# ScalarE's order in linear attention, and where the output weight of layer 1 is asked for

## The diff under test

In `linear_attention` ScalarE's list for a step changes its order. It was cast, logarithm and exponential, normalisation (all of iteration i) and then the copy of iteration i-3. It becomes logarithm and exponential, copy of iteration i-3, cast, normalisation. In `layer1` the buffer `wo` is allocated, and its transfers are asked for, ahead of GLA's projection, behind the first GLA weights; `walr`, `wq` and `wk` are allocated and asked for (heads 0 and 1) in a new function `ask_gla` just ahead. GpSimd's list within `project_gla_qk` keeps the weights of heads 2 and 3. In `layer0` the same two new functions are called one after the other.

```diff
@@ layer0
-    wo = out_proj_load(C, I["ev_out_w"][0], 12)
+    wo = out_proj_alloc(C, 12)
+    ask_out_proj(C, wo, I["ev_out_w"][0])
@@ out_proj_load becomes two functions
+def out_proj_alloc(C, nk):
     C.wo_in = C.event("wo_in", sw=True)
     C.wo_n = nk
+    return C.sbuf_r("wo", [128, nk, D], BF16)
+
+def ask_out_proj(C, wo, Wout):
+    for k in range(C.wo_n):
+        C.nc.gpsimd.dma_start(out=wo[:, k, :], in_=Wout[k * 128:(k + 1) * 128, :]).then_inc(*C.wo_in.inc())
@@ layer1
     C.release_right(1)
-    project_gla_qk(C, C.hnT)
-    wo = out_proj_load(C, I["od_out_w"][0], 16)
+    wo = out_proj_alloc(C, 16)
+    mg = C.mark()
+    ask_gla(C)
+    ask_out_proj(C, wo, I["od_out_w"][0])
+    project_gla_qk(C, C.hnT, mg)
     linear_attention(C)
@@ new
+def ask_gla(C):
+    g, Win = C.nc.gpsimd, C.I["od_in_w"][0]
+    C.walr = C.sbuf("walr", [128, KT, 16], BF16)
+    C.wq = C.sbufs("wq", 2, [128, KT, 128], BF16)
+    C.wk = C.sbufs("wk", 2, [128, KT, 128], BF16)
...
+    g.dma_start(out=C.walr[:], in_=wslice(Win, 5120, 16)).then_inc(*C.walr_in.inc())
+    for h in range(2):
+        ask_gla_head(C, h)
@@ project_gla_qk, pool()
-        nc.gpsimd.dma_start(out=walr[:], in_=wslice(Win, 5120, 16)).then_inc(*walr_in.inc())
-        for h in range(4):
-            if h >= 2:
-                nc.gpsimd.wait_ge(*k_mm.at((h - 2) * 4 + 3))
...
+        for h in range(2, 4):
+            nc.gpsimd.wait_ge(*k_mm.at((h - 2) * 4 + 3))
+            ask_gla_head(C, h)
@@ linear_attention, act()
         for step in range(N + 5):
             it = step - 2
             if 0 <= it < N:
+                mx = it % 2
+                s.wait_ge(*(agged.at(4 * it + 3) if mx == 0 else var_made.at(it // 2)))
+                s.activation(rst[it % 2][:, :, 0], mv[it % 2][:, :, 1], AF.Ln, bias=EPS).then_inc(*logged.inc())
+                s.wait_ge(*logged.at(it))
+                s.activation(rst[it % 2][:, :, 0], rst[it % 2][:, :, 0], AF.Exp, scale=-0.5).then_inc(*rooted.inc())
+            it = step - 5
+            if it >= 0:
...
+                s.wait_ge(*f_turned.at(it))
+                if b > 0 and c % 4 == 0 and mx == 0:
+                    s.wait_ge(*y_stored.at(b - 1))
+                s.copy(stg[:, mx * 8:(mx + 1) * 8, (c % 4) * 128:(c % 4 + 1) * 128], ptr[:]).then_inc(*f_copied.inc())
+            it = step - 2
+            if 0 <= it < N:
                 c, mx = it // 2, it % 2
                 s.wait_ge(*st_new.at(4 * it + 3))
                 s.wait_ge(*o_mm.at(it))
...
-                s.wait_ge(*(agged.at(4 * it + 3) if mx == 0 else var_made.at(it // 2)))
-                s.activation(rst[it % 2][:, :, 0], mv[it % 2][:, :, 1], AF.Ln, bias=EPS).then_inc(*logged.inc())
...
-            it = step - 5
-            if it >= 0:
...
-                s.copy(stg[:, mx * 8:(mx + 1) * 8, (c % 4) * 128:(c % 4 + 1) * 128], ptr[:]).then_inc(*f_copied.inc())
```

More of the change, by code:

```diff
@@ L646, in layer0 @@
     C.release(m0)
-def out_proj_load(C, Wout, nk):
-    nc = C.nc
-    wo = C.sbuf_r("wo", [128, nk, D], BF16)
+def out_proj_alloc(C, nk):
     C.wo_in = C.event("wo_in", sw=True)
     C.wo_n = nk
[L656 to L661, removed]
+    return C.sbuf_r("wo", [128, nk, D], BF16)
+def ask_out_proj(C, wo, Wout):
+    for k in range(C.wo_n):
+        C.nc.gpsimd.dma_start(out=wo[:, k, :], in_=Wout[k * 128:(k + 1) * 128, :]).then_inc(*C.wo_in.inc())
 def out_proj_run(C, F, wo, order, operand, pe_waits, sp, o_mm):
@@ L2096, in project_ret_qk, with ask_gla_head, project_gla_qk @@
     C.release(m)
-def project_gla_qk(C, hnT):
+def ask_gla(C):
[3 more added lines that the diff above has]
+    C.wk = C.sbufs("wk", 2, [128, KT, 128], BF16)
+    C.walr_in = C.event("walr_in", sw=True)
+    C.wq_in, C.wk_in = C.slots("wq_in", 2, sw=True), C.slots("wk_in", 2, sw=True)
+    g.dma_start(out=C.walr[:], in_=wslice(Win, 5120, 16)).then_inc(*C.walr_in.inc())
+    for h in range(2):
+        ask_gla_head(C, h)
+def ask_gla_head(C, h):
+    g, Win = C.nc.gpsimd, C.I["od_in_w"][0]
+    g.dma_start(out=C.wq[h % 2][:], in_=wslice(Win, 3072 + h * 128, 128)).then_inc(*C.wq_in[h % 2].inc())
+    g.dma_start(out=C.wk[h % 2][:], in_=wslice(Win, 3584 + h * 128, 128)).then_inc(*C.wk_in[h % 2].inc())
+def project_gla_qk(C, hnT, m):
     nc, I, eblast = C.nc, C.I, C.eblast
@@ L2104, in project_gla_qk @@
     v, s, t_ = nc.vector, nc.scalar, nc.tensor
-    m = C.mark()
-    walr = C.sbuf("walr", [128, KT, 16], BF16)
+    walr, wq, wk, walr_in, wq_in, wk_in = C.walr, C.wq, C.wk, C.walr_in, C.wq_in, C.wk_in
     alrT = C.sbuf("alrT", [16, L], F32)
@@ L2110, in project_gla_qk @@
     keep = C.sbuf("keep", [128, 4, 128], F32)
-    wq = C.sbufs("wq", 2, [128, KT, 128], BF16)
-    wk = C.sbufs("wk", 2, [128, KT, 128], BF16)
     pl = C.psums("pl", 2, [128, 512], F32)
@@ L2120, in project_gla_qk @@
     kstg = C.sbufs("kstg2", 2, [128, 4, 128], BF16)
-    walr_in, gate_in = C.event("walr_in", sw=True), C.event("gate_in", dma=True)
-    wq_in, wk_in = C.slots("wq_in", 2, sw=True), C.slots("wk_in", 2, sw=True)
+    gate_in = C.event("gate_in", dma=True)
     q_stored, k_stored, kst_stored = C.slots("q_stored", 3), C.slots("k_stored", 3), C.slots("kst_stored", 2)
@@ L2129, in pool @@
     def pool():
-        nc.gpsimd.dma_start(out=walr[:], in_=wslice(Win, 5120, 16)).then_inc(*walr_in.inc())
-        for h in range(4):
-            if h >= 2:
-                nc.gpsimd.wait_ge(*k_mm.at((h - 2) * 4 + 3))
-            nc.gpsimd.dma_start(out=wq[h % 2][:], in_=wslice(Win, 3072 + h * 128, 128)).then_inc(*wq_in[h % 2].inc())
-            nc.gpsimd.dma_start(out=wk[h % 2][:], in_=wslice(Win, 3584 + h * 128, 128)).then_inc(*wk_in[h % 2].inc())
+        for h in range(2, 4):
+            nc.gpsimd.wait_ge(*k_mm.at((h - 2) * 4 + 3))
+            ask_gla_head(C, h)
     def sp():
@@ L2384, in act @@
             if 0 <= it < N:
+                mx = it % 2
[5 more added lines that the diff above has]
+            if it >= 0:
+                c, mx = it // 2, it % 2
+                b = c // 4
+                s.wait_ge(*f_turned.at(it))
[4 more added lines that the diff above has]
+            if 0 <= it < N:
                 c, mx = it // 2, it % 2
@@ L2393, in act @@
                 ins.then_inc(*st_cast.inc())
-                s.wait_ge(*(agged.at(4 * it + 3) if mx == 0 else var_made.at(it // 2)))
-                s.activation(rst[it % 2][:, :, 0], mv[it % 2][:, :, 1], AF.Ln, bias=EPS).then_inc(*logged.inc())
-                s.wait_ge(*logged.at(it))
-                s.activation(rst[it % 2][:, :, 0], rst[it % 2][:, :, 0], AF.Exp, scale=-0.5).then_inc(*rooted.inc())
                 if mx == 0:
```

## The computation

```python
proj = hn @ od_in_w[i]
q_r, k_r, v_r, g_r, q_g, k_g, v_g, a_lr, g_g = split_cols(proj, ...)
y_c = retention_mixer(q_r, k_r, v_r, g_r, ret_norm_g[i])
y_d = gla_mixer(q_g, k_g, v_g, a_lr, g_g, gla_gate_w[i], gla_gate_b[i], gla_norm_g[i])
mix = jnp.concatenate([y_c, y_d], axis=-1) @ od_out_w[i]
```

## The kernel as it stood

| | |
|---|---|
| median of 3 runs | 2638.93 us (2635.82 to 2639.48) |
| the profiled execution | 2655.99 us |
| its span, slowest core | 2654.5 us (the eight cores 2616.0 to 2654.5) |
| TensorE busy | 2085.1 us, 79% |
| VectorE busy | 1059.4 us, 40% |
| ScalarE busy | 854.7 us, 32% |
| GpSimd busy | 482.9 us, 18% |

### Profiler output for the unedited kernel

The page is one execution under the profiler, slowest core; times in us unless marked ns, Lnnn a source line. Parts: engine busy times, 40 slices in busy tenths (PEclk is TensorE's granted clock), DMA queues, the critical chain, the costliest instruction groups (busy, mean ns, idle before and its releaser), DMA issues.

```text
span 2654.5 us, 33596 instructions; the slowest of 8 cores (2616.0 to 2654.5 us)
## 1 busy us (share of the span) xinstructions
PE 2085.1 (79%) x11151; PEld 1027.8 (39%) x11151; DVE 1059.4 (40%) x1784; ACT 854.7 (32%) x1693; POOL 482.9 (18%) x450
## 2 busy tenths in 40 slices
PE   3258639566669999999999985935445999999997
PEld 2123215344434444444444432413332444444443
DVE  6417648667734211131130343428570332222112
ACT  3416429533322210131143311517561121122112
POOL 0000015332200221221100134013231012112200
PEclk8578769777779999999999997967677999999987
DMA  5144340300030786887845525575746148779844
GB/s 152 18 80 87 81 72 2 57 25 19 21 58 1 72 80 65 83 74 73 98 119 123 108 65 91 88 163 155 198 123 145 38 49 79 71 73 142 83 45 96
DMA packets 469910, 217.15 MB, mean 82 GB/s; under 512 B 377408, under 2 KB 451168, under 8 KB 469616
## 3 DMA queue, kind: packets, MB, share of 16 engines
q0 software_dynamic: 320864, 96.03, 35.2%
q1 hardware_dynamic: 148880, 118.98, 15.6%
HBM read 254.10 MB, written 56.87 MB: 117 GB/s over the span
## 4 chain that ended last, share of the span: by engine, by line
PE 60%; DMA 6%; DVE 5%; issue 3%; SPq 3%; ACT 3%; POOLq 1%; POOL 1%; DVEq 0%; ACTq 0%; PEldq 0%
PE gps L406 12%; PE ups L416 12%; PE dps L437 10%; PE pv L1899 8%; PE po L692 7%; DMA Gc<-d_G 2%; PE pq L2192 1%; PE pA L2028 1%; DMA wd<-ffn_down_w 1%; POOLq L174 1%; PE pk L2197 1%; SPq L2327 1%; PE pB L2028 1%; DVE Y L1778 1%; SPq L2326 1%
## 5 line engine op out<-in xcount | busy, mean ns | idle before, releaser
L406 PE MATMUL gps<-hnT,wg 128*128 128x512 bf16 x1408 | 335.7, 382 | 4.8 <-DVEq L174 2.4
L416 PE MATMUL ups<-hnT,wu 128*128 128x512 bf16 x1408 | 334.2, 380 | 0.0
L437 PE MATMUL dps<-aT,wd 128*128 128x512 bf16 x1408 | 328.6, 393 | 3.1 <-DMA wd<-ffn_down_w 1.7
L554 DVE TENSOR_TENSOR aT<-ups,sg 128x512 bf16<-128x512 f32 x176 | 121.7, 691 | 471.2 <-PE ups L416 437.7
L499 ACT ACTIVATE sg<-gps 128x512 f32<-128x512 f32 x176 | 105.0, 597 | 543.1 <-PE gps L406 543.1
L1899 PE MATMUL pv<-wv,hnT 128*128 128x512 bf16 x1024 | 223.1, 381 | 6.7 <-POOLq L174 6.7
L437 PEld LDWEIGHTS dps<-aT,wd 128*128 128x128 bf16 x1408 | 141.0, 100 | 176.4 <-issue 56.2
L406 PEld LDWEIGHTS gps<-hnT,wg 128*128 128x128 bf16 x1408 | 138.3, 98 | 173.3 <-issue 12.2
L289 POOL DMA_DIRECT2D wg<-ffn_gate_w x88 | 77.5, 880 | 698.6 <-PE ups L416 659.4
L416 PEld LDWEIGHTS ups<-hnT,wu 128*128 128x128 bf16 x1408 | 138.1, 98 | 167.3 <-issue 5.4
L1899 PEld LDWEIGHTS pv<-wv,hnT 128*128 128x128 bf16 x1024 | 100.6, 98 | 129.1 <-issue 9.7
(11 more groups left out here) (363 smaller groups left out, 3312.8 us busy)
## 6 DMA issues: line engine op xcount, KB each, us to landing
wg<-ffn_gate_w POOLq DMA_DIRECT2D x88, 256.0 KB, 4.6
wu<-ffn_up_w POOLq DMA_DIRECT2D x88, 256.0 KB, 5.6
wd<-ffn_down_w POOLq DMA_DIRECT2D x32, 704.0 KB, 8.6
xt<-x SPq DMA_DIRECT2D x16, 512.0 KB, 5.0
wv<-od_in_w POOLq DMA_DIRECT2D x8, 1024.0 KB, 10.8
d_V<-vs SPq DMA_DIRECT2D x64, 128.0 KB, 1.8
d_G<-vs SPq DMA_DIRECT2D x64, 128.0 KB, 1.8
Vc<-d_V SPq DMA_DIRECT2D x16, 512.0 KB, 5.3
```

Of the source, the lines that this page charges most:

```text
L406: ins = t_.matmul(gps[n % 2][:], wg[w % 3][:, k, :], hnT[:, k, t0:t0 + 512], start=(k == 0), stop=(k == KT - 1))
L416: ins = t_.matmul(ups[n % 2][:], wu[w % 3][:, k, :], hnT[:, k, t0:t0 + 512], start=(k == 0), stop=(k == KT - 1))
L437: ins = t_.matmul(dps[n % 2][:], wd[w % 2][:, f, :], aT[:, f, blk * 512:(blk + 1) * 512], start=(f == 0), stop=(f == FT - 1))
L554: v.tensor_tensor(aT[:, ft, blk * 512:(blk + 1) * 512], ups[n % 2][:], sg[n % 2][:], ALU.mult).then_inc(*acted.inc())
```

## Expected

The bound was taken as a loop over all engines with chunk loads joined to it, no engine's busy share. Terms -23.8+2.4+4.1-11.7+0.8+1=-27.2 took the median 2638.93 to 2612 us, range 2596 to 2628.

## Timing with the edit

The edit saved 0.95% of the run time.

The ratio of the changed kernel to the kernel before is 0.9905, 95% interval 0.9883 to 0.9926; on the median of before, 2638.35 us by then, that is 2613 us, 25 us less. The forecast was 2612. Of the four timed runs two were disturbed by a lower clock on one die and are left out; the others took 2615.26 and 2611.41 us. Those 17 us lie behind the stage: the two slowest cores of that execution took 644 and 639 us from the output projection's first request to the end, the other six 618 to 625, and the changed kernel's eight 619 to 624.

What follows compares the result with a forecast made beforehand.

Steps and rivals of the forecast that it cites:

- Start, -23.8: Start of attention: without `wo` beside the first chunks, the first even normalisation comes 23.8 us earlier.
- Projection, +1, ends 0 and 15: GLA's projection, where `wo` now loads: costs 1 us, between 0 and 15 if `oq`'s and `ok`'s buffers are delayed.
- The ordinary gap, 12.0: Between even normalisations without a store: 12.0 us where the mean was 11.6, so ten gaps cost +4.1 us.
- The start's two gaps, +2.4: First two gaps of attention, no copy in the first odd iteration: 23.1 us against 20.7, +2.4.
- The store gaps, -11.7: Three gaps with a store: store and next chunk asked for earlier, 15.7 us each, 47.1 against 58.8 in sum.
- Tail, +0.8: Last even normalisation to last copy: 15.0 us where it was 14.2, +0.8, ends 0 and 2.
- Sum, -27.2: All terms together: 27.2 us less than the median of 2638.93, so 2612.
- One of the signs that I named: Sign in attention's chunks: `rst`, L2468 and L2470 on VectorE last over 0.5 us in most chunks.
- the missed `fin` at 2595: Rival, ordinary gaps: VectorE's small instructions get ahead of GpSimd's `fin`, gaps of 10.6, total 2595; chance 0.13.
- shrunken front gain: Rival, start: `wo` costs in the projection or first chunks load no faster, half of 23.8 lost, 2624; chance 0.12.
- a change that does nothing: Rival: the start's 42 us are latency, the store's gap load time; gain under 5, total 2636; chance 0.06.
- The slower case: Rival, attention's loop: moved work adds in full, 15.3 us a gap, total 2661; decides from 13.8; chance 0.06.

Runs made afterwards that it cites:

- e1: The changed kernel with ScalarE's old order, so only the output weight is asked for early; ratio 0.9911 to the kernel before.
- e2: The kernel before with ScalarE's new order only, the weight still asked for behind the projection; ratio 1.0000 to the kernel before.
- e10: The changed kernel with four chunk buffers in place of three, chunks loaded four ahead; ratio 0.9903 to the kernel before.
- e9: e7 with two places for the turned tiles, so the copy behind a store needn't wait for it to land; ratio 0.9830 to the kernel before.
- e7: The changed kernel with both the cast ahead of the logarithm and VectorE's one-input instructions; ratio 0.9850 to the kernel before.
- e11: e7 with four chunk buffers and the store issued behind the next chunk's request; median 2574.47 us, ratio 0.9750 to the kernel before.
- e4: The changed kernel with VectorE's mean term and mean square made by instructions with one tensor input; ratio 0.9870 to the kernel before.
- e3: The changed kernel with the cast put back ahead of the logarithm, the copy still ahead of the normalisation; ratio 0.9849 to the kernel before.

## Afterwards

### Why the prediction was right, point by point

- **Start, -23.8.** Measured -24.7 (B), which e1 and e2 give to the weight alone (-24.3 and 0.0). Chunk 1 was scored 15.9 us behind the first request, where I had 16.6.
- **Projection, +1, ends 0 and 15.** Measured +1.2 (A), with e1 +0.5 and e2 -0.5, so within its scatter; the mean of A over the twelve kernels with the early weight gives +0.9. I had looked for the cost in the stores' buffers. From the first `pq` to attention's request the time is 80.5 us where it was 79.9, so the other half of the +1.2 lies ahead of the first `pq`. The bounds of the DMA work were right: the queue was full until 1705 and head 2's weights still in time.
- **The ordinary gap, 12.0.** Measured 11.88, least 11.6, and the odd normalisation 7.7 us behind the even one (7.9). Ten gaps cost +3.9 on the mean of the cores (+4.1). Of the two waits for `fin`, the one of the square is there in every chunk. The one of `rst` is in 62 of the 80 ordinary gaps, and in these the even normalisation comes 4.10 us behind the odd one, which is the 4.1 of the working. In the other 18 `rst` came later for want of the chunk, and the way took 4.64. So "just in time" was nearly right for the load: it sets the step in one ordinary gap of four or five and costs 0.12 us on the mean, and e10 got back 0.14.
- **The start's two gaps, +2.4.** Measured 22.25 against 20.74, +1.5. The four steps between normalisations were 6.6, 4.0, 7.6 and 4.1 on core 1 where I had 7.0, 4.1, 7.9 and 4.1: each odd one was priced a little high, as in the ordinary gap.
- **The store gaps, -11.7.** Measured -12.5 (D), 15.7 a gap as forecast. That it is the very number is luck: the store leaves 1.4 us ahead of the even normalisation on the mean (1.0 in the working), and the chunk is scored 15.45 us behind it (15.0), and the two cancel. Single gaps are 14.1 to 17.2 us long. The part itself is the order's (e1 58.5, e2 47.0). e9 bears out, in the kernel of e7, that with three buffers the landing is hidden, and e11, with four, that a store gap shrinks when the chunk is asked for ahead of the store.
- **Tail, +0.8.** Measured +0.3: 14.52 against 14.21 from the last even normalisation to the last copy; the term was mis-sized by 0.5.
- **Sum, -27.2.** The stage gave -31.3+1.2=-30.1, the device time -25 (-20 to -31). The mechanism is shown, but that 2612 and 2613 lie 1 us apart is luck: neither measure is that sharp, and by the stage the forecast fell short by 3 us, as five of its six terms were a little too cautious.

The terms that missed are small: the start's two gaps and the tail, +3.2 forecast and +1.8 measured. One of the signs that I named failed in part: `rst`, the square and the sum were all to last over 0.5 us in most chunks, which the square does in 128 of 128, `rst` in 76 and the sum in none. Of the rivals, the missed `fin` at 2595 is out: the square never missed it, and where `rst` did the gap was longer (12.2 us against 11.8) and not 10.6. The gain is to be had in part by the form of the instructions, and e4 shows that this alone gives 5 us of the stage, not the 14 that I had put on it. The rivals of the shrunken front gain and of a change that does nothing are out by B. The slower case would have needed gaps of 13.8; the longest single ordinary gap was 13.3, though e3 shows that what it feared is real in part: the cast in the chain costs the changed kernel 12.8 us of the stage.

What stays open: why the ratio of e7 isn't below e3's where its stage is 1.7 us shorter, and why that of e2 gave nothing where the stage gave 7.0 us. Both differences are smaller than the intervals, and one long run is half of the second.

### What to carry to other kernels

An instruction that is moved early to release another engine has to be priced by what it moves back: here the new order gave 7.0 us of the stage net, while the cast that went back in it cost 12.8, which came in when it was put where its engine waits anyway. A short instruction that lasts long in a profile can be a wait inside it: look for another engine's instruction that ends at the same moment, and over all chunks, not in one. Idle time for a load is no bound until an experiment with one more buffer says so: the same buffer gave 0.2 us of the stage to the changed kernel and 9.5 to one whose chain had been shortened. And when a row has gone from a list of waits, look for it under the name of the new buffer.

### What the runs showed of the hardware

- VectorE's small instructions with two SBUF inputs, met by GpSimd's product, lasted until it ended: the square in 128 of 128 places of the changed kernel, `rst` over 0.5 us in 76 of 128, up to 1.85 us on the core shown for 128x4 elements that take 0.16 otherwise, their ends within 0.03 us of the product's. The one-input form never did, at 0.205 and 0.266 us an instruction of 128x1 elements.
- A 4 MB weight cast on its way held the DMA engines full from 1664 to 1705, yet SyncE's small stores beside it cost TensorE nothing that could be told (40.13 us from head 0's first matmul to head 2's with and without it): `oq`'s landing took 1.9 us on the median and 10.2 at the most, and each buffer is needed again only two to three iterations of 5 us later.
- At the start of attention SyncE's longest request took 14.03 us with the weight beside it and 5.16 without (in the changed kernel's whole stage).
